# Order of the last two attention quarters on ScalarE, VectorE and TensorE, with one subtraction moved into the last scan

## The edit

On ScalarE `exps(3)` comes after `split(10)` in place of before `attn_hi(0)`, `norms(3)` comes after `split(11)`, `attn_hi(2)` comes right behind it and ahead of `probs_T(3)`, and `gelu(1)` comes after `probs_T(3)`. On TensorE `attend(2)` and the first part of `out_unit(0)` stand ahead of `probs_T(3, 0)`, and the first part of `out_unit(1)` between the two halves of the transposes. On VectorE the scan is cut into `scan_terms` (the elementwise products) and `scan` (the scans proper); `attn_lo(0)` and `gelu_in_half(1)` stand between the two for block 4, and `split(11)`, `lru_mix` and `states` change places. The other four blocks call the two functions one after the other.

```diff
@@ TensorE
             probs_T(2, 1)
             attend(1)
+            attend(2)
+            out_unit(0, 0, 2)
             probs_T(3, 0)
-            attend(2)
+            out_unit(1, 0, 2)
             probs_T(3, 1)
-            out_unit(0, 0, 2)
-            out_unit(1, 0, 2)
             attend(3)
@@ ScalarE
             norms(2)
-            exps(3)
             attn_hi(0)
             gelu(0)
             probs_T(2)
             split(10)
-            norms(3)
+            exps(3)
             probs_Tb(2)
             attn_hi(1)
+            split(11)
+            norms(3)
+            attn_hi(2)
+            probs_T(3)
             gelu(1)
-            split(11)
-            probs_T(3)
             split(12)
-            attn_hi(2)
             probs_Tb(3)
@@ VectorE
-            def scan(b):
+            def scan_terms(b):
                 n = LENS[b]
                 dve.wait_ge(lru_root, b + 1)
                 dve.wait_ge(xc_gated, LC * (b + 1))
...
                 link(ins)
+
+            def scan(b):
+                n = LENS[b]
                 for c in range(LC):
                     k = (LC * b + c) % RING_S
...
             smp_lo()
+            scan_terms(4)
+            attn_lo(0)
+            gelu_in_half(1)
             scan(4)
             recips(3)
-            attn_lo(0)
-            gelu_in_half(1)
             split(10)
+            attn_lo(1)
+            split(11)
+            lru_mix(0)
+            attn_lo(2)
             states()
-            attn_lo(1)
-            lru_mix(0)
             lru_mix(1)
-            split(11)
-            attn_lo(2)
             split(12)
```

More of the change, by code:

```diff
@@ L1703, in _ @@
             rstds(2)
+            scan_terms(0)
             scan(0)
@@ L1739, in _ @@
             taps(9, 3)
+            scan_terms(1)
             scan(1)
@@ L1769, in _ @@
             taps(15, 3)
+            scan_terms(2)
             scan(2)
@@ L1795, in _ @@
             taps(18, 3)
+            scan_terms(3)
             scan(3)
```

## What the kernel has to compute

```python
def _layer(x, mode, ck, cv, conv_prefix, h0, ...):
    u = _rmsnorm(x, g_mix)
    q, k, v, xb, yb = jnp.split(u @ w_in + b_in, [Q_END, K_END, V_END, X_END], axis=-1)
    attn = _sink_attend(...)   # p = exp(s - m); p = p / (sum(p) + exp(sink - m)); out = p @ v
    xc, nconv = _causal_conv(xb, conv_prefix, conv_w, conv_b)
    lru, nh = _rg_lru(xc, h0, w_a, b_a, w_i, b_i, lam)   # h = a_t * h + b_t over time
    mix = jnp.concatenate([attn, lru * jax.nn.gelu(yb)], axis=-1)
    h = x + mix @ w_out + b_out
    gate, up = jnp.split(_rmsnorm(h, g_ffn) @ w_ffn_in, [D_FF], axis=-1)
    y = h + (jax.nn.silu(gate) * up) @ w_ffn_out
```

## The kernel as it stood

| what | before |
|---|---|
| time, median of 3 runs | 422.61 us (422.06 to 422.65) |
| the profiled execution: its time, its span | 422.46 us, 420.6 us |
| spans of the 8 cores | 418.2 to 420.6 us |
| TensorE busy, whole span | 407.5 us (97%) |
| VectorE busy | 310.3 us (74%) |
| ScalarE busy | 261.8 us (62%) |
| TensorE, ScalarE, VectorE busy in 188 to 194 us | 4.12, 6.00, 5.29 of 6.00 us |
| TensorE, ScalarE, VectorE busy in 194 to 200 us | 5.66, 5.49, 5.93 of 6.00 us |
| TensorE busy in 200 to 220 us | 20.00 of 20.00 us |
| granted TensorE clock in 170 to 220 us | 1.00 |

### Its profile

How to read it: one execution, slowest core, us unless ns; L and a number is a source line. 1 busy time by engine, 2 the same in 40 slices (tenths; PEclk the granted TensorE clock), 3 DMA queues, 4 the chain that set the end, 5 groups by cost and what they waited for, 6 DMA issues and landing times.

```text
span 420.6 us, 7057 instructions; the slowest of 8 cores (418.2 to 420.6 us)
## 1 busy us (share of the span) xinstructions
PE 407.5 (97%) x2744; PEld 361.1 (86%) x2744; DVE 310.3 (74%) x601; ACT 261.8 (62%) x451; POOL 17.5 (4%) x39
## 2 busy tenths in 40 slices
PE   7999999999999999998999999999999999999992
PEld 3888776777996886875999999999999999999992
DVE  2856928999999978789998777777777775555503
ACT  4944639999857789999768444454454445444301
POOL 1011101150000001000000000000000000000000
PEclk9999999999999999999999999999999999999998
DMA  7996593340003323227873666555565557564002
GB/s 207 294 293 232 157 310 122 101 139 0 2 2 101 111 90 113 77 88 254 288 229 130 206 193 182 184 180 168 195 201 178 160 166 217 166 182 137 2 2 101
DMA packets 18865, 64.77 MB, mean 154 GB/s; under 512 B 2492, under 2 KB 2780, under 8 KB 18832
## 3 DMA queue, kind: packets, MB, share of 16 engines
q1 hardware_dynamic: 15840, 55.48, 42.3%
q0 software_dynamic: 2704, 8.66, 6.3%
q10 hardware_dynamic: 288, 0.18, 0.2%
HBM read 63.10 MB, written 1.34 MB: 153 GB/s over the span
## 4 chain that ended last, share of the span: by engine, by line
PE 73%; ACT 12%; DVE 8%; DMA 4%; issue 2%; DVEq 0%; ACTq 0%
PE bank L606 21%; PE bank L607 21%; PE bank L608 21%; PE bank L693 4%; DMA xrow<-in_x_tok 3%; PE bank L644 3%; ACT s_p L1094 2%; DMA vec<-in_vecs 2%; DVE xc L1429 2%; PE bank L652 2%; ACT s_p L1101 2%; DVE qq L1461 1%; ACT x_hi L1011 1%; ACT xrow L973 1%; ACT qq L1048 1%
## 5 line engine op out<-in xcount | busy, mean ns | idle before, releaser
L1003 ACT ACTIVATE w_hi<-w_raw 128x1024 fp32r<-128x1024 f32 (+1 forms) x76 | 78.8, 1037 | 86.5 <-PE bank L608 86.5
L1351 DVE TENSOR_TENSOR w_lo<-w_raw,w_hi 128x1024 fp32r<-128x1024 f32 (+1 forms) x76 | 90.4, 1190 | 14.5 <-ACT w_hi L1003 14.5
L606 PE MATMUL bank<-u_hi,w_hi 128*128 128x260 f32 x352 | 99.6, 283 | 0.4 <-DVE u_lo L1845 0.3
L607 PE MATMUL bank<-u_lo,w_hi 128*128 128x260 f32 x352 | 99.4, 282 | 0.0
L608 PE MATMUL bank<-u_hi,w_lo 128*128 128x260 f32 x352 | 99.3, 282 | 0.0
L606 PEld LDWEIGHTS bank<-u_hi,w_hi 128*128 128x128 f32 x352 | 66.2, 188 | 0.9 <-DVE u_lo L1845 0.8
L608 PEld LDWEIGHTS bank<-u_hi,w_lo 128*128 128x128 f32 x352 | 66.3, 188 | 0.0
L607 PEld LDWEIGHTS bank<-u_lo,w_hi 128*128 128x128 f32 x352 | 66.1, 188 | 0.0
L606 PE MATMUL bank<-x_hi,wx_hi 128*128 128x512 f32 (+2 forms) x160 | 60.6, 379 | 1.2 <-DVE wx_lo L1345 1.2
L607 PE MATMUL bank<-x_lo,wx_hi 128*128 128x512 f32 (+2 forms) x160 | 55.8, 349 | 0.0
L608 PE MATMUL bank<-x_hi,wx_lo 128*128 128x512 f32 (+2 forms) x160 | 55.6, 348 | 0.0
(11 more groups left out here) (231 smaller groups left out, 675.3 us busy)
## 6 DMA issues: line engine op xcount, KB each, us to landing
w_raw<-in_units SPq DMA_DIRECT2D x70, 512.0 KB, 4.3
w_raw<-in_units SPq DMA_DIRECT2D x16, 448.0 KB, 3.8
xrow<-in_x_tok POOLq DMA_DIRECT2D x12, 512.0 KB, 4.4
head<-in_head SPq DMA_DIRECT2D x8, 512.0 KB, 10.5
xo<-in_xl SPq DMA_DIRECT2D x4, 516.0 KB, 9.7
raw_a<-in_xh SPq DMA_DIRECT2D x4, 512.0 KB, 11.2
raw_b<-in_xh SPq DMA_DIRECT2D x4, 512.0 KB, 10.1
hT<-in_xl POOLq DMA_DIRECT2D x1, 1040.0 KB, 6.1
```

Of the source, the lines that this page charges most:

```text
L606: MM(out, wh, xh, start=first, stop=False)
L607: MM(out, wh, xl, start=False, stop=False)
L1003: A(dst[:, 0:m], raw(n)[:, 0:m], ACT.Copy).then_inc(whi_ready, 1)
L1351: TT(dst[:, 0:m], raw(n)[:, 0:m], hi[:, 0:m], ALU.subtract).then_inc(w_ready, 1)
```

## Expected

ScalarE was taken as the bound where the change acts; minus 1.0 us for TensorE, then plus 1.6, made a net loss of 0.6 us: 422.6 + 0.6 = 423.2 us. Expected was 423.1 us, range 422.0 to 424.1.

## Timing with the edit

About level: a run takes 0.34% more time than it did.

| what | before | after |
|---|---|---|
| time, median | 422.50 us (422.06 to 422.93, 6 runs) | 424.00 us (423.30 to 424.22, 6 runs) |
| ratio to before | | 1.0034, 95% interval 1.0021 to 1.0047 |
| the profiled execution: its time, its span | 422.46 us, 420.6 us (core 7) | 424.03 us, 422.2 us (core 3) |
| mean of the eight cores' spans in it | 419.45 us | 420.71 us |
| start of the product of quarter 0 to start of the last matmul, slowest core | 234.88 us | 235.69 us |

The kernel is 0.34% slower, 1.5 us.

The account below looks back on a forecast made before the run.

Parts of the forecast that it names:

- the net loss: At the third output unit: minus 1.0 us, then plus 1.6 us, leaves 0.6 us lost, which stays to the end.
- the mis-sized term of the sum: Third output unit, waiting for ScalarE's read of the gate unit: both about 0.6 us later, given as a 0.6 us loss.
- TensorE's earlier gain: On TensorE, the product of quarter 2 starts near 191.85 in place of 192.89 us, a gain of 1.0 us.
- a wait ahead of the last product: On TensorE: the low part of quarter 3 slips about 0.6 us like the gate read, giving back the earlier 1.0 us.
- The sum: Over the changed stretch: minus 1.0, then plus 1.6, net 0.6 us lost; 422.6 + 0.6 = 423.2 us.
- The way to the other side: VectorE frees quarter 1's low part sooner, ScalarE's stall vanishes, TensorE's waiting shrinks 1 us net: 421.6 us; faster by over 0.2%: 0.19.

## Afterwards

### Why the prediction was right, and which term was too small

The main cause: in the changed order ScalarE, which had no pause in this stretch and sets its pace, stands idle for 0.92 us ahead of its copy of the transposed probabilities of quarter 3. This costs every core at least 0.8 us from the product of quarter 0 to the last matmul: 235.7 us for 234.9 to 235.1. The pause has two sources of about the same size.

- 0.44 us of it comes from TensorE: the transposes stand behind the product of quarter 2 and a part of the output unit, and that product waits 1.80 us for a low part that VectorE makes behind a weight subtraction. With that low part put ahead of the subtraction the transposes started 0.05 us behind the scaling that they need, ScalarE's pause fell to 0.48 us and the 235.7 to 235.3 us on all eight cores; the kernel took 1.0009 times (0.9995 to 1.0023) the time of before in place of 1.0034 (1.0021 to 1.0047), two intervals that just overlap.
- The other 0.48 us comes from ScalarE's own list. It scales quarter 3, makes one copy of 0.37 us and then asks for transposes of what it has just scaled, which take 0.60 us. Before, two copies, a half gelu and a weight copy, some 2 us of work, stood between the two. That this pause goes when work is put there is shown: with one weight copy moved into it, and TensorE's wait of 1.80 us left as it was, the two cores that met nothing else had no pause there, a new one of 0.50 us ahead of the second copy, and took 235.3 us too. No run took both parts away, so that the loss would then be nothing is not shown.

Point by point:

- The forecast said that ScalarE bounds the stretch and that a shift behind it goes into the end. Right: from the third output unit to the last matmul the kernels take 216.6 and 216.5 us.
- It said that the product of quarter 2 comes 1.0 us earlier. Right: 0.94 us.
- It said that ScalarE's copy of the transposes comes 0.7 us later with a pause of 0.7 us ahead of it. The mechanism was right and the size too small: 1.00 us later, a pause of 0.92. It gave 2.30 us from the start of the product to the copy; they took 2.48 us (190.72 to 193.20), of which the product and the part of the output unit took 1.84 for the 1.8 forecast and the transposes with the handing over to ScalarE 0.64 for 0.5. The product itself began 0.10 us later than placed. The forecast placed the exponentials and reciprocals of quarter 3, but not its scaling, and so did not see that ScalarE would pause for 0.48 us even with TensorE free.
- It said that the third output unit comes 0.6 us later and that this is the net loss. Measured 0.92 us there and 0.81 us at the last matmul. This is the mis-sized term of the sum: 0.8 for 0.6 us. It read the unit as waiting for ScalarE's read already before; the profile shows no idle time ahead of it there, and 0.49 us after.
- It said that TensorE's earlier gain is given back as a wait ahead of the last product. Right: TensorE stands idle for 1.07 us there.
- The sum had no term for anything outside this stretch, and the time rose by 1.5 us, not by 0.8. The forecast of 423.1 us lies 0.9 us below the 424.0 measured, which is 0.1 us inside the upper end of its range; the mechanism accounts for about half of the rise, and that the number lies in the range at all is in part luck. It held a change within 0.2% for the likeliest (0.55) and gave the slower one that came, 0.34%, a chance of 0.26.
- What makes the other 0.7 us stays open; this was seen. The clock: on one core of eight in the profiled execution it fell to half behind the 1.80 us wait and cost it 1.03 us. With seven idle matmuls in that wait the clock did not fall there in the profiled execution, the stretch still cost 0.8 us, and the time was 1.0021 times that of before (1.0007 to 1.0035), 0.9 us more, against 1.0034 (1.0021 to 1.0047). This fits a part of the clock in the 0.7 us, but the two intervals overlap. The end: from the start of the last matmul to the end of the span went 0.41 us more in the mean of the eight cores, and 2.0 us more on the slowest core than on the slowest core before. 0.5 us of that is a last matmul of 1.24 for 0.70 us, at a granted clock of 0.50 for 1.00, which came on three of eight cores in both kernels; 1.5 us is the time behind the issue of the last store, which differed by up to 1.7 us between the cores of one execution (2.3 to 4.0 us). Why it took longer was not tried.
- The way to the other side, an earlier low part of quarter 1 and 421.6 us, was not met. With that low part made earlier ScalarE still stood idle for 0.48 us, and the time was no lower than before.

On the page of the Trainium skill "PSUM — Partial Sum Buffer", section "Engine vs sequencer instructions", the queues of ScalarE and VectorE are strictly first in, first out. The trace agrees: ScalarE stood idle for 0.92 us with a weight copy of 1.05 us two places further down its list, which needs nothing of the two instructions ahead of it; moved ahead of them it ran without a wait on two of the cores.

### What to carry to other kernels

Where one engine runs without a pause and another waits for it, the waiting engine's gap is not the place to gain: moving its work ahead only pays if the busy engine's next input comes no later. Before reordering, place the outputs that the busy engine reads next and see that each is ready when its list gets to it; here the product gained 0.94 us and the copy behind it lost 1.00. Where an engine's list has a step that comes back to it through another engine (here scaling, transpose, copy), leave work of its own between the two: with 0.37 us of it in place of some 2 us ScalarE paused for 0.48 us even when TensorE was free. A reorder over three in-order lists is one change: with VectorE's part alone the kernel took 427.29 us.

### What the runs showed of the hardware

The granted clock fell to half on only some cores for the same wait of the same kernel. In the three kernels where TensorE stood idle for 1.80 us ahead of the product of quarter 2, it fell on 6 of 24 cores in the profiled executions; in the four where that wait was 1.30 us or less, or filled with matmuls, it fell on none of 32. With VectorE's part alone, where TensorE stood idle for 4.38 us on core 0, it fell on all eight. In the first three kernels a fall cost 1.0 to 1.6 us of the stretch.

The clock also falls at the end of the kernel, where TensorE has little left to do, on some cores before the last matmul and on others behind it: that matmul took 0.70 us at a granted clock of 1.00 and 1.24 us at 0.50.

A 128x128 matmul on float32 data stands in the trace as two instructions of 0.12 us each (28 for 14 in 3.39 us), so filler costs twice what its count suggests.

With a weight copy moved about 1 us ahead its weights had not landed on three of eight cores, and it waited there up to 0.44 us.
